# The state half's output product moved into the delta half's projection stage, with its gate applied in the last chain

## The diff under test

The state half's product with `w_proj_ssm` no longer has a code of its own. Its source y is kept in the residual's region, saved to DRAM, loaded back in step 18 of the delta half's stage and rounded into `h_hi`, `h_lo`; the product runs there as two last chunks of `Columns`, and its result goes to DRAM without the gate. One chunk of q is taken into the state half in its place, ahead of the second gate chunk, which now ends the state half. The state half has 8 chunks (16 steps), the delta half's stage 11 (22 steps). The riders move with it: in the delta half the heads come in steps 11 to 14 instead of 14 to 17, the elimination in steps 15 to 18, and the two transposing scatters in steps 19 and 20; one of these was in `delta_solve` before. The last two output tiles are written to DRAM in `delta_solve`. In the last chain three arrays of 2 MB are loaded instead of two, and GpSimd multiplies the state half's product with its gate, ahead of the sums.

```diff
 class GatedSum:
     def on_pool(self, pool):
+        pool.wait_ge(self.summands_in, 16 * len(self.loads))
+        for m in range(KD):
+            v = self.merged[:, m, :]
+            self.core.nc.gpsimd.tensor_tensor(v, v, self.factor[:, m, :], ALU.mult).then_inc(self.gated, 1)
+        pool.wait_ge(self.gated, KD)
...
             if m % 2:
                 dve.wait_ge(self.scaled, m + 1)
+                dve.wait_ge(self.gated, m + 1)
...
 class States:
-            + [((13, 2 + k // 2), "turn_y", k) for k in range(4)] + [((14, 0), "turn_y", k) for k in range(4, KD)])
+            + [((13, 2 + k // 2), "turn_y", k) for k in range(4)]
+            + [((15, k // 2 - 2), "turn_y", k) for k in range(4, KD)])
...
+        if s == 14:
+            self.end_vector(dve)
+            self.end_scales(dve)
+        if s == 15:
+            for k in (5, 7):
+                self.end_keep(dve, k)
...
-class StatesOut:
...
 class Deltas:
-    SUM_STEPS = (2, 4, 6, 8)
-    MEAN, INVERT, NORMS, V_FLIPS, K_FLIPS = 9, 10, 12, 12, 13
-    HEADS = {14: (0, 1), 15: (2, 3), 16: (4, 5), 17: (6, 7)}
+    SUM_STEPS = (1, 2, 4, 6)
+    MEAN, INVERT, NORMS, V_FLIPS, K_FLIPS = 7, 8, 10, 10, 15
+    HEADS = {11: (0, 1), 12: (2, 3), 13: (4, 5), 14: (6, 7)}
+    GATHER, ELIMINATE = 15, {15: (1, 9), 16: (9, 16), 17: (16, 23), 18: (23, 31)}
+    LOWER, UPPER = 19, 20
+    STATES_IN, STATES = 18, (18, 19)
     AT_TILE = (1, 3)
-    SOLVE, EARLY = 17, 5
...
+    def round_states(self, act, half):
+        act.wait_ge(self.states_in[half], 16)
+        self.columns.wait_source_free(act, half, self.STATES[0] // 2)
+        self.core.nc.scalar.activation(self.half_states(self.core.h_hi, half), self.half_states(self.states, half), ACT.Copy
+                                       ).then_inc(self.states_rounded, 1)
...
-        if s == self.SOLVE:
+        if s == self.GATHER:
             dve.wait_ge(self.used, 2 * G_HEADS)
             self.small.gather(dve)
-            self.small.eliminate(dve, 1, self.EARLY)
-        if s == self.SOLVE + 1:
-            self.small.eliminate(dve, self.EARLY, 31)
-            self.small.clear_scratch(dve)
-            dve.wait_ge(self.lower_cleared, 1)
+            dve.wait_ge(self.turned, 10)
+        if s in self.ELIMINATE:
+            first, end = self.ELIMINATE[s]
+            self.small.eliminate(dve, first, end)
+            if end == SmallInverse.B - 1:
+                self.small.clear_scratch(dve)
+        if s == self.LOWER:
+            dve.wait_ge(self.lower_cleared, 2)
             self.small.scatter_lower(dve)
+        if s == self.UPPER:
+            dve.wait_ge(self.upper_cleared, 1)
+            self.small.scatter_upper(dve)
...
 def delta_solve(...):
         @block.vector
         def _(dve):
-            for q in range(4):
-                small.scatter_upper(q).then_inc(scattered, 1)
             side.factors(dve)
...
 class Third:
+        plan.insert(len(plan) - 1, self.qkv_chunk(0))
...
-    plan = ([(Columns.CONVOLVED, chunk(QKV_COL, c), lambda m, c=c: qkv[:, 4 * c + m, :], ACT.Silu, 4 * c)
-             for c in range(KQ // 4)]
+    plan = ([third.qkv_chunk(c) for c in range(1, KQ // 4)]
...
+            + [(Columns.BY_FEATURE, lambda k, c=c: third.w_proj_s(k, c * BANK, BANK),
+                lambda m, c=c: states_out_dram[:, 4 * c + m, :], ACT.Copy, None) for c in range(2)])
```

More of the change, by code:

```diff
@@ L514, with __init__ @@
 class GatedSum:
[L515 to L519, removed]
+    SEMS = ("summands_in", "gated", "scaled", "added_pool", "added_dve", "source_rested")
+    def __init__(self, core, rows, merged, gate, factor, loads, sems):
+        self.core, self.rows, self.merged, self.gate, self.factor, self.loads = core, rows, merged, gate, factor, loads
+        self.summands_in, self.gated, self.scaled, self.added_pool, self.added_dve, self.source_rested = sems
     def load(self, sp):
@@ L1233, in dense_chain @@
         if gated_sum:
-            side_src, side_w, summand, loads = gated_sum
+            side_src, side_w, summand, factor, loads = gated_sum
             rows_side = Rows(ring, side_src, KD, side_w, own("side", Rows.SEMS), order=range(KD))
-            summed = GatedSum(core, rows_side, src, summand, loads, own("sum", GatedSum.SEMS))
+            summed = GatedSum(core, rows_side, src, summand, factor, loads, own("sum", GatedSum.SEMS))
         turned = Turn(core, *turn, own("turn", Turn.SEMS)) if turn else None
@@ L2186, in tap, with conv_index, base @@
         c, m = divmod(n, 4)
-        at = back * self.tiles + self.plan[c][4] + m
-        return self.taps[:, at:at + 1]
+        (taps, bias, tiles), first = self.plan[c][4]
+        at = back * tiles + first + m
+        return taps[:, at:at + 1]
+    def conv_index(self, n):
+        return n - 4 * sum(entry[0] != self.CONVOLVED for entry in self.plan[0:n // 4])
+    def base(self, n):
+        c, m = divmod(n, 4)
+        (taps, bias, tiles), first = self.plan[c][4]
+        return bias[:, first + m:first + m + 1]
     def passes(self, c, half, m, k):
@@ L2254, in spill @@
         if kind != self.CONVOLVED:
-            for m in range(4):
+            for m in range(2 if c + 1 == len(self.plan) else 4):
                 n = 4 * c + m
@@ L2261, in wait_spilled, with left_over, wait_source_free @@
     def wait_spilled(self, sp):
-        e = 4 * len(self.plan) - self.n_conv
+        e = 4 * len(self.plan) - self.n_conv - 2
         for b in range(2):
             sp.wait_ge(self.spilled[b], 16 * (e // 2))
+    def left_over(self):
+        to = self.plan[-1][2]
+        return [(to(m), self.staging[:, m % 2, :]) for m in (2, 3)]
+    def wait_source_free(self, engine, half, chunks):
+        self.units.wait_used(engine, half, (1, 4)[half] * chunks)
     def convolve(self, dve, c):
@@ L2276, in convolve @@
                     ins.then_inc(self.conv_steps, 1)
-                    dve.wait_ge(self.conv_steps, (CONV_K - 2) * n + back)
+                    dve.wait_ge(self.conv_steps, (CONV_K - 2) * self.conv_index(n) + back)
             ins.then_inc(self.convolved, 1)
@@ L3137, in job @@
         mm.then_inc(self.made, 1)
[L3139 to L3145, removed]
     def clip(self, act, h):
@@ L3220, in on_scalar @@
                 self.scale_y(act, t, 0)
+        if s == 14:
+            self.take_root(act, 1)
+            for t in range(2):
+                self.scale_y(act, t, 1)
+        if s == 15:
+            for k in (4, 6):
+                self.keep_y(act, k)
     def between(self, act, c, m):
@@ L3225, in between @@
                 self.keep_y(act, k)
[L3226 to L3236, removed]
     def start(self, dve, s):
@@ L3622, in ready, with chain_into_states @@
         pe.wait_ge(self.rested, k + 1)
-def chain_into_states(core, ident, ones, src, out_w, gain, gate, up, down, first, second, words, plan, conv, product, following,
+def chain_into_states(core, ident, ones, src, out_w, gain, gate, up, down, first, second, words, plan, following,
                       states, turn):
@@ L3630, in chain_into_states @@
              ("gated", Gated.SEMS, Gated.STARTS), ("down", Rows.SEMS, {}), ("norms", TwoNorms.SEMS, {}),
-             ("columns", Columns.SEMS, {}), ("states", States.SEMS, {}), ("turn", Turn.SEMS, {}),
-             ("product", StatesOut.SEMS, {})]
+             ("columns", Columns.SEMS, {}), ("states", States.SEMS, {}), ("turn", Turn.SEMS, {})]
     names = [f"{part}_{n}" for part, sems, _ in parts for n in sems]
@@ L3707, in _ @@
                 rider.on_scalar(act, s)
+                if s + 1 == columns.steps:
+                    follow.round(act, 0, 0, 1, KD // 2, BANK)
                 if s % 2:
                     columns.store(act, s // 2, rider)
[L3710 to L3717, removed]
-            follow.round(act, 0, 0, 1, KD // 2, BANK)
         @block.vector
@@ L3747, in _ @@
                 columns.rest(dve, s + 1)
-                if s == columns.steps - 1:
-                    states_out.rest_weights(dve, 0)
                 rider.on_vector(dve, s)
@@ L3817, in scatter_lower, with scatter_upper @@
         B = self.B
+        dve.wait_ge(self.kept, 2)
         for q in range(4):
             self.core.nc.vector.transpose(self.quadrant(self.lower, q), self.by_row[B * q:B * (q + 1)])
-    def scatter_upper(self, q):
+    def scatter_upper(self, dve):
         B = self.B
-        return self.core.nc.vector.transpose(self.quadrant(self.upper, q), self.by_column[B * q:B * (q + 1)])
+        for q in range(4):
+            self.core.nc.vector.transpose(self.quadrant(self.upper, q), self.by_column[B * q:B * (q + 1)])
 class Deltas:
-    SEMS = ("merged_saved", "cleared", "hot_ready", "squared", "summed", "mean_ready",
+    SEMS = ("gate_saved", "cleared", "hot_ready", "squared", "summed", "mean_ready",
             "root_ready", "inverted", "factors_ready", "factors_saved", "k_factors", "q_factors", "normed", "turned",
@@ L3864, in heads, with head_rows, half_states, save_states @@
```

(93 more changed lines are left out.)

90 lines of the change are left out of this document (40 added, 50 removed).

## The computation

```python
gate_ssm, gate_gdn = ...                      # D_MODEL columns each of proj = h @ w_in[l]
y_ssm = mamba2_mixer(ssm_z, ssm_xbc, ssm_dt, ...)
y_gdn = gdn_mixer(gdn_qkv, gdn_z, gdn_a, gdn_b, ...)
merged = (jax.nn.sigmoid(gate_ssm) * (y_ssm @ w_proj_ssm[l])
          + jax.nn.sigmoid(gate_gdn) * (y_gdn @ w_proj_gdn[l]))
x = x + merged @ w_out[l]
```

## Baseline

| | us |
|---|---|
| time before, median of 3 runs (lowest, highest) | 3166.65 (3165.42, 3171.66) |
| the profiled execution: its own time, its span | 3172.19, 3170.3 |
| TensorE busy (share of the span) | 3035.5 (96%) |
| VectorE busy (share) | 1709.4 (54%) |
| ScalarE busy (share) | 1220.0 (38%) |
| GpSimd busy (share) | 273.0 (9%) |
| start of the delta half's stage, of `delta_solve`, of the last chain | about 2315, 2597, 2690 |

### One profiled run, no edit

How to read it: one execution, slowest core, us unless ns; L and a number is a source line. 1 busy time by engine, 2 the same in 40 slices (tenths; PEclk the granted TensorE clock), 3 DMA queues, 4 the chain that set the end, 5 groups by cost and what they waited for, 6 DMA issues and landing times. The chain is left out here.

```text
span 3170.3 us, 38724 instructions
## 1 busy us (share of the span) xinstructions
PE 3035.5 (96%) x14886; PEld 2527.3 (80%) x14886; DVE 1709.4 (54%) x2563; ACT 1220.0 (38%) x1714; POOL 273.0 (9%) x259
## 2 busy tenths in 40 slices
PE   8989999999989999999989999999999978999998
PEld 6778888888778888888778888878777868788887
DVE  3365666547775434359665334385645575454332
ACT  3354433334374222243563222346434535232222
POOL 0010000007400000018000000000200031000000
PEclk9989999999999999999999999999999989999998
DMA  5211223222123332222123322224232521422321
GB/s 171 81 41 54 91 95 106 93 82 80 52 51 103 97 93 94 100 87 80 29 78 96 103 93 93 93 94 133 70 117 86 186 73 57 163 93 93 105 94 53
DMA packets 180905, 289.65 MB, mean 91 GB/s; under 512 B 12013, under 2 KB 112065, under 8 KB 180250
## 3 DMA queue, kind: packets, MB, share of 16 engines
q1 hardware_dynamic: 180761, 287.72, 27.9%
HBM read 268.67 MB, written 10.60 MB: 88 GB/s over the span
## 5 line engine op out<-in xcount | busy, mean ns | idle before, releaser
L300 DVE TENSOR_TENSOR w_lo<-ring,w_hi 128x2048 fp32r<-128x2048 f32 (+2 forms) x224 | 509.7, 2276 | 620.8 <-ACT w_hi L294 620.7
L229 PE MATMUL psum<-h_hi,w_hi 128*128 128x512 f32 x1824 | 718.9, 394 | 6.3 <-DVE w_lo L300 3.6
L231 PE MATMUL psum<-h_hi,w_lo 128*128 128x512 f32 x1824 | 712.1, 390 | 0.0
L230 PE MATMUL psum<-h_lo,w_hi 128*128 128x512 f32 x1824 | 711.8, 390 | 0.0
L294 ACT ACTIVATE w_hi<-ring 128x2048 fp32r<-128x2048 f32 (+2 forms) x224 | 423.4, 1890 | 675.9 <-PE psum L231 652.4
L229 PE MATMUL psum<-s_hi,w_hi 128*128 128x512 f32 x1088 | 430.4, 396 | 9.6 <-DVE s_lo L407 5.4
L231 PE MATMUL psum<-s_hi,w_lo 128*128 128x512 f32 x1088 | 427.4, 393 | 0.0
L230 PE MATMUL psum<-s_lo,w_hi 128*128 128x512 f32 x1088 | 425.7, 391 | 0.0
L229 PEld LDWEIGHTS psum<-h_hi,w_hi 128*128 128x128 f32 x1824 | 343.7, 188 | 86.9 <-issue 10.1
L230 PEld LDWEIGHTS psum<-h_lo,w_hi 128*128 128x128 f32 x1824 | 343.7, 188 | 73.1 <-issue 2.4
L231 PEld LDWEIGHTS psum<-h_hi,w_lo 128*128 128x128 f32 x1824 | 343.4, 188 | 72.4
(11 more groups left out here) (471 smaller groups left out, 3527.9 us busy)
## 6 DMA issues: line engine op xcount, KB each, us to landing
ring<-in_w_in SPq DMA_DIRECT2D x66, 1024.0 KB, 5.1
ring<-in_w_up SPq DMA_DIRECT2D x44, 1024.0 KB, 5.2
ring<-in_w_down SPq DMA_DIRECT2D x33, 1024.0 KB, 4.9
ring<-in_w_gate SPq DMA_DIRECT2D x22, 1024.0 KB, 5.3
ring<-in_w_ffn_in SPq DMA_DIRECT2D x22, 1024.0 KB, 5.0
ring<-in_w_out SPq DMA_DIRECT2D x16, 1024.0 KB, 5.0
ring<-in_w_ffn_down SPq DMA_DIRECT2D x11, 1024.0 KB, 4.9
residual<-sum_rows SPq DMA_DIRECT2D x16, 256.0 KB, 5.6
```

The costliest lines, as they stand in the source:

```text
L229: nc.tensor.matmul(bank, l_hi, r_hi, start=start, stop=False)
L230: nc.tensor.matmul(bank, l_hi, r_lo, start=False, stop=False)
L231: return nc.tensor.matmul(bank, l_lo, r_hi, start=False, stop=stop)
L300: self.core.nc.vector.tensor_tensor(lo, self.core.raw(s, a)[:, :, 0:n], hi.bitcast(F32), ALU.subtract).then_inc(r.split[s], 1)
```

## On the chip

Change in run time: -0.81%.

The changed kernel takes 3141.04 us (median of 4 runs, 3139.24 to 3146.07), the kernel before 3169.15 us beside it (4 runs, 3165.42 to 3171.76; its median of 3 runs ahead of the change was 3166.65). The ratio is 0.9919, 95% interval 0.9907 to 0.9931: 0.8% faster, or 26 us with an interval of 22 to 29. The predicted time was 3147.5 us, 19 us faster.

The account below looks back on a forecast made before the run. TensorE was taken to bound the kernel where the change acts, except around the solve's start. Gains of 12.8, 3.6, about 2.5 and about 2 us (sum 20.9) less some 2 us gave net 19 us: 3147.5 us, range 3141 to 3156.

Parts of the forecast that it names:

- the product costs TensorE the same wherever it stands: State half's product, moved to the delta half's stage: TensorE work as much as before, 192 matmuls, only elsewhere.
- The barrier: Start of the solve: of TensorE's 15.8 us idle at the barrier, 12.8 come back, about 3 stay.
- VectorE was to be through before TensorE's last step: End of delta half's stage: elimination in steps 15 to 18, scatters in 19 and 20, VectorE through before TensorE's last step.
- The 3.6 us that TensorE lost to a late `w_lo`: In 2550 to 2570 us, VectorE's gather stood ahead of a `w_lo`; TensorE's lost 3.6 us go.
- The corners: In the solve, without the second scatter, VectorE's factors and ScalarE's corners come earlier: about 2.5 of 3.6 us back.
- The clock: Two stretches after TensorE stopped, clock 0.59 and 0.76: should stay near 1, about 2 us back.
- The costs: y's way through DRAM, the state half's last transposes behind VectorE's sums, two more waits at step 18: some 2 us.
- GpSimd's multiplies with the gate: Last chain: eight multiplies, 8 x 1.29 = 10.3 us of GpSimd, fit before its first sum, if narrowly behind the third load.
- The way to slower: `w_lo` late in steps 15 to 18 (four times 3.6 us), gating unhidden (10.3 us): about 3173 us; chance of slower 0.03.

## Looking back

### Why the prediction was right, and too small

The prediction gave 3147.5 us with a range of 3141 to 3156, from waits of TensorE that would go, less some costs. The median of 3141.04 us lies at the very edge of that range, and two of the four runs (3139.24 and 3139.52 us) are below it: the mechanism was right in the main, the gain came out 6.5 us larger, and that the range held was in part luck.

The main cause of the measured 26 us is that VectorE's chain for the 32x32 inverses (gather, elimination, two scatters, some 46 us) no longer stands behind TensorE's end, nor in front of work that TensorE waits for. Before, 27.6 us of it came after the stage's last weight half had been split, when TensorE had 12.8 us left: TensorE waited 15.8 us at the barrier. After, 8.0 us of it are left against 14.9, and the wait is 1.7 us. Putting the elimination and the second scatter back, with the product still moved, brought a wait of 13.4 us and cost 13.3 us of time (3154.29 us against 3141.04): half of the gain. The other half is smaller waits and the clock, as the points below show it from the traces.

Point by point:

- That the product costs TensorE the same wherever it stands was right: 14886 matmuls in both.
- The barrier: 12.8 of its 15.8 us were promised, 3 being left for the barrier itself. It left 1.7, and 14.1 came back. VectorE was to be through before TensorE's last step; it ended 6.9 us before TensorE, inside that step of 11 us, and that was enough.
- The 3.6 us that TensorE lost to a late `w_lo` (VectorE's part of a weight half, made late because the gather stood ahead of it) went, as said. What the sum lacked is the clock behind them, 0.85 over 10 us, 1.5 us, and a second wait for `w_lo` in the state half, 1.2 us, which is gone with the old product.
- The corners (the blocks that ScalarE prepares for the second round of products, behind VectorE's second scatter and its factors): 2.5 of 3.6 us of waiting were promised, 3.3 came. The mechanism was right: with the scatter alone put back into the solve the wait was 5.1 us and the kernel took 3146.76 us, 5.7 us more.
- The clock was the term most mis-sized: "about 2" us, for the start of the solve alone. The two rounds of products there took 5.36 and 5.47 us before and 3.81 and 3.84 after, 3.2 us; with the 1.5 behind the `w_lo` it gave 4.7. The Trainium skill, in TensorE: Matmul & The Clock Gate, Part 1, says that throttled is the default and that activity releases it; by that, idle time is followed by slow matmuls. The traces agree: 0.59 in the gap and 0.76 over the 13 us behind it before, 1.00 throughout after. But not every wait was followed by slow products: in two experiments the second round took 3.84 us behind waits of 3.2 and 3.4 us.
- The costs (y's way through DRAM, the state half's last transposes, two more waits in step 18) were put at 2 us. They are 0.9 us at those transposes and 0.9 at a product of the solve (L4116) that the sum did not name, 1.8. The way of y through DRAM and the waits of step 18 show nothing in TensorE's waits.
- GpSimd's multiplies with the gate were put at 10.3 us, to be hidden "if narrowly". They took 14.19 us, slowed by VectorE (see the last section), and ended 1.07 us before the first sum; with all but a sliver of them left out the kernel took 3140.96 us.

The forecast sum was 20.9 - 2 = 19 us. With the measured sizes it is 14.1 + 4.8 + 1.5 + 3.3 + 3.2 - 1.8 = 25.1 us, against 26 in the times. That is one pair of traces, which also differ where the change does nothing: in the one of after TensorE reached the third block 1.8 us earlier and had a clock of 0.91 instead of 0.80 over the first 20 us there (about 1.6 us), but lost 1.6 us in the scan and 1.8 us in the last chain and behind. These about cancel; the sum is good to a microsecond or two and no better. The way to slower that it named, `w_lo` late in steps 15 to 18 and the gating in front of the sums, did not come: there is no wait for a `w_lo` in the stage. (Its price was given as about 3173 us; 3147.5 + 14.4 + 10.3 is 3172.)

How much of it is the order of the riders alone? In the kernel before, with the flips of k behind the heads and the elimination spread to fill VectorE's idle time, the kernel took 3156.51 us and the barrier wait was 8.5 us: 10 of the 26 us. That the rest needs the moved product is argued and not shown: the change leaves TensorE 7 steps behind the heads, this order 3, and with 3 no place was tried for the second scatter ahead of the solve.

Did the product's new form gain anything by itself? With the product moved but the elimination and the second scatter late, the kernel was still 12.1 us faster than before. In the two traces the stretch from TensorE's first product of the third block to the end of its wait for `s_lo` in the last chain is 11.0 us shorter, and 10.3 of that have a name: 2.4 at the barrier, 4.8 in waits for `w_lo`, 1.5 in the clock behind them, 1.6 in the second round of products (3.84 us instead of 5.47), 1.8 in the clock at the boundary of the two halves (0.91 over 20 us before, 1.00 here, which is told of below), less the costs of 1.8. About a microsecond is left for the new form, within what two traces differ by anyway.

### What to carry to other kernels

An engine's side chain that must be done by the end of a stage is to be measured from the last piece of the main pipeline that the same engine still has to deliver: what stands behind that piece, less what the bottleneck engine has left, plus 1.0 us for the barrier, is what the bottleneck waits there (15.8, 13.4, 14.1 and 8.5 us in the four kernels here where that engine ended last). Work of the bottleneck engine that can stand anywhere can be worth moving behind the point where such a chain may start, though it saves nothing of its own. And a wait on TensorE can cost more than its length, through slow matmuls behind it: here 1.5 us on top of one of 3.6, and 1.4 on top of one of 5.1. That price can't be read off the wait's length, as the next section shows, so a forecast should carry it as a range.

### What the runs showed of the hardware

The slow matmuls behind a wait do not follow its length. At the start of the solve TensorE does 32 matmuls behind the barrier and 32 more behind ScalarE's corners; each round takes 3.81 to 3.84 us at full clock. The wait ahead of each round and the round itself, in one trace of each kernel (us):

| kernel | wait, first round | wait, second round | above full clock, together |
|---|---|---|---|
| before | 15.8, 5.36 | 3.6, 5.47 | 3.2 |
| the change, elimination and second scatter put back | 13.4, 5.54 | 3.4, 3.84 | 1.7 |
| before, flips of k behind the heads | 14.1, 5.70 | 3.2, 3.84 | 1.9 |
| the same, elimination spread to fill VectorE's idle time | 8.5, 6.76 | 2.2, 5.46 | 4.6 |
| the change, second scatter alone put back | 1.7, 3.81 | 5.1, 5.29 | 1.4 |
| the change | 1.7, 3.81 | 0.3, 3.84 | 0 |

The shortest of the four long waits was followed by the slowest first round:

```profile
2576.25 6.76 PE L4193 MATMUL psum<-work 128*128 128x128 f32 x32 [8.53 <-PEq L106]
2585.19 5.46 PE L4193 MATMUL psum<-ring,residual 128*128 128x128 f32 x32 [2.17 <-ACT ring L4228]
```

One trace of each kernel can't tell whether the kernel or the execution decides this.

An idle time of 2 us on TensorE between the two halves cost clock in some traces and none in others. The stretch of 20 us around it in the trace of the changed kernel, and then in that of the kernel with the elimination and the second scatter put back, after the same 1.94 us of idle time (the last figures are clock, DMA share and GB/s):

```profile
2284.70:2304.70 20.00, 18.07 (x73) 14.50 (x72) 4.59 (x2) 7.19 (x8) 0.23 (x2) 0.91 0.68 228
```

```profile
2283.30:2303.30 20.00, 18.06 (x80) 14.62 (x79) 5.27 (x3) 8.11 (x9) 0.23 (x2) 1.00 0.59 192
```

TensorE is busy for the same time and gets through 73 matmuls in one and 80 in the other: a clock of 0.91 over 20 us is 1.8 us, and nothing in this part of the two programs differs. With the old product, where the idle time is 2.08 us, all three traces have 0.91; with the moved one, one of four. Whether that is the 0.14 us or chance stays open. In the scan that follows the solve, which the change doesn't touch, TensorE took 12.5 us from its first product to the wait of 1.36 us that all traces have, at a clock of 0.86, in the profiled run of the change, and 10.9 us, at 1.00, in that of the kernel without gating.

GpSimd and VectorE held each other up here. Six of the eight gating multiplies took about 1.3 us and two 3.3 us, the two that began while VectorE made a `w_lo`; those `w_lo`, which had begun during the multiply before, took 3.30 and 2.85 us. With the gating left out the same two took 2.29 us each. Each took longer by about what the other engine's instruction in progress still had to run: the `w_lo` by 1.0 and 0.6 us against 1.1 and 0.7, the multiplies by 2.0 us against 2.1. The first line gives the least, median and longest duration in ns, the others are VectorE's timeline:

```profile
L541 POOL TENSOR_TENSOR work<-work x8: 1287/1295/3344, 2691.8 to 2702.7; 128x512 f32<-128x512 f32 x8
```

```profile
2691.95 3.30 DVE L300 TENSOR_TENSOR w_lo<-ring,w_hi 128x2048 fp32r<-128x2048 f32 x1 [0.58 <-ACT w_hi L294]
2701.99 2.85 DVE L300 TENSOR_TENSOR w_lo<-ring,w_hi 128x2048 fp32r<-128x2048 f32 x1 [6.74 <-ACT w_hi L294]
```

The Trainium skill, in GPSIMD Engine Reference, section 8, Key points, says that GpSimd shares its SBUF interfaces with VectorE and contends with instructions that have two SBUF inputs; these are of that kind, and the trace agrees. This lengthened the gating from the 10.3 us of eight times 1.29 to 14.19 us, which left 1.07 us of margin in the last chain.
